# Expert 0's tokens gathered ahead of the sort, the other experts' tokens inside jobs 0 and 1

### What does this kernel compute?

```python
def moe(h, router_w, router_b, w1, w3, w2):
    t = h.reshape(b * n, d)                                   # 128 tokens of 1024, for each of two groups
    logits = (t @ router_w).astype(jnp.float32) + router_b.astype(jnp.float32)
    top_v, top_i = lax.top_k(logits, TOP_K)                   # TOP_K = 2
    wts = jax.nn.softmax(top_v, axis=-1)
    gates = jnp.sum(jax.nn.one_hot(top_i, N_EXPERTS, dtype=jnp.float32) * wts[..., None], axis=1).astype(t.dtype)
    out = gates[:, 0:1] * swiglu(t, w1[0], w3[0], w2[0])
    for e in range(1, N_EXPERTS):
        out = out + gates[:, e:e + 1] * swiglu(t, w1[e], w3[e], w2[e])
    return out.reshape(b, n, d)                               # 8 x (1024 x 3584, twice, and 3584 x 1024), float32
```

### Which lines change?

Experts are gathered in three sets instead of two halves: expert 0 alone (96 columns) ahead of job 0, experts 1 to 3 (288 columns) inside job 0, and 4 to 7 (384 columns) inside job 1. The sort, its follow-ups and the two later `take` matrices come after the copies of expert 0's gathered tokens on VectorE. On TensorE the last adaLN product goes ahead of the router's products, and the rank products stand between the two halves of the token transposes. On ScalarE the exponential of the gap goes behind the gather's copies.

```diff
-BATCH = 4
-BATCHES = EXPERTS // BATCH
+SETS = ((0, 1), (1, 4), (4, EXPERTS))
+SET_OF_NEXT = {0: 1, 1: 2}
...
-            if at_chunk:
-                for g in range(NG):
-                    turn_tokens(range(4), g)
-                turn_tokens(range(4, KT), 0)
-            turn_tokens(range(4, KT), 1)
+            if not at_chunk:
+                turn_tokens(range(4, KT), 1)
...
         ada_products(1, 10, lambda: norm_rows(3))
+        ada_products(1, 11)
         halves_at["router"] = reach()
...
         h_chunks(3, route)
-        ada_products(1, 11)
+        for g in range(NG):
+            turn_tokens(range(4), g)
         pe.wait_ge(chosen_ready, 1)
         b = bank()
         mm(b[:, 0:8], earlier, chosen[:, 0, :], True, True)
...
         mm(b[:, 8:16], ones, chosen[:, 0, :], False, True)
         mm(b[:, 16:24], ones, chosen[:, 0, :], True, False)
         done(mm(b[:, 16:24], ones, chosen[:, 1, :], False, True))
+        for g in range(NG):
+            turn_tokens(range(4, KT), g)
         pe.wait_ge(evac_done, turn[0])
...
-        def gather(batch, c, n):
-
+        def gather(r, n, c):
+
+            before, (a, b_) = len(SETS) * r + n, SETS[n]
+            bank_of_c = (6 if n else 0) + c % 2
             if c < 2:
-                pe.wait_ge(take_built, batch + 1)
+                pe.wait_ge(take_built, before + 1)
             else:
-                pe.wait_ge(hg_odd if c % 2 else hg_even, KT // 2 * batch + c // 2)
-            if batch == 0 and c % 4 == 0:
+                pe.wait_ge(hg_odd if c % 2 else hg_even, KT // 2 * before + c // 2)
+            if n == 0 and c % 4 == 0:
                 pe.wait_ge(tok_rest, 2 + c // 2)
-            if batch == 1 and c == 0:
+            if n == 2 and c == 0:
                 pe.wait_ge(aux_copied, 8)
             for g in range(NG):
                 for part in (tok_hi, tok_lo):
-                    last = mm(ps[:, c % 2, 0:BATCH * SLOTS] if batch == 0 else ps[:, 6 + c % 2, 0:BATCH * SLOTS],
-                              part[:, g, c * P:(c + 1) * P], take[:, n, g, :], g == 0 and part is tok_hi,
-                              g == NG - 1 and part is tok_lo)
+                    last = mm(ps[:, bank_of_c, 0:(b_ - a) * SLOTS], part[:, g, c * P:(c + 1) * P], take[n][:, g, :],
+                              g == 0 and part is tok_hi, g == NG - 1 and part is tok_lo)
             last.then_inc(hg_full, 1)
...
             for q in range(4):
-                if e % BATCH == 0:
-                    pe.wait_ge(hg_even, KT // 2 * batch + q + 1)
-                    pe.wait_ge(hg_odd, KT // 2 * batch + q + 1)
+                for n, (a, _b) in enumerate(SETS):
+                    if e == a:
+                        pe.wait_ge(hg_even, KT // 2 * (len(SETS) * r + n) + q + 1)
+                        pe.wait_ge(hg_odd, KT // 2 * (len(SETS) * r + n) + q + 1)
                 up(0, q)
...
-                    if s in (3, 4) and e % BATCH == 1 and e < EXPERTS - BATCH:
-                        gather(batch + 1, 4 * (s - 3) + q, e // BATCH + 1)
+                    if s in (3, 4) and e in SET_OF_NEXT:
+                        gather(r, SET_OF_NEXT[e], 4 * (s - 3) + q)
...
-                gather(BATCHES * r, c, 0)
+                gather(r, 0, c)
...
         h_tokens(tok_hi)
-        act.wait_ge(gap_ready, 1)
-        act.activation(gap_exp, gap, ACT.Exp).then_inc(gap_exp_done, 1)
 
         def round_of(r):
             for c in range(0, KT, 2):
-                hg_copy(BATCHES * r, c, 0)
+                hg_copy(r, 0, c)
+            if r == 0:
+                act.wait_ge(gap_ready, 1)
+                act.activation(gap_exp, gap, ACT.Exp).then_inc(gap_exp_done, 1)
...
         scale_rows(3)
         ada_rows_out()
-
-
+        ada_rows_out()
         b = full()
...
-        ada_rows_out()
         rest_of_tokens(0)
         rest_of_tokens(1)
...
         def build_take(n):
 
+            a, b = SETS[n]
             for g in range(NG):
-                wanted = rank[:, g, BATCH * n:BATCH * (n + 1)].rearrange("p (e o) -> p e o", o=1)
-                last = dve.tensor_tensor(take[:, n, g, :].rearrange("p (e s) -> p e s", e=BATCH),
-                                         C("slot_ids").rearrange("p (o s) -> p o s", o=1).to_broadcast([P, BATCH, SLOTS]),
-                                         wanted.to_broadcast([P, BATCH, SLOTS]), ALU.is_equal)
+                wanted = rank[:, g, a:b].rearrange("p (e o) -> p e o", o=1)
+                last = dve.tensor_tensor(take[n][:, g, :].rearrange("p (e s) -> p e s", e=b - a),
+                                         C("slot_ids").rearrange("p (o s) -> p o s", o=1).to_broadcast([P, b - a, SLOTS]),
+                                         wanted.to_broadcast([P, b - a, SLOTS]), ALU.is_equal)
             last.then_inc(take_built, 1)
...
         def gate_values():
 
+            order_experts()
+            order_of_loads()
             build_take(1)
-            order_of_loads()
+            build_take(2)
             order_choices()
             ada_mods(1, 10, 11)
             dve.wait_ge(gap_exp_done, 1)
...
-        order_experts()
         build_take(0)
         rest_of_tokens(2)
         rest_of_tokens(3)
```

More of the change, by code:

```diff
@@ L216, in _build @@
     arena = sb("arena", [P, 8192])
-    with nc.sbuf_tensor("take", [P, BATCHES, NG, BATCH * SLOTS], F32R) as take:
+    with nc.sbuf_tensor("take", [P, NG * EXPERTS * SLOTS], F32R) as take_flat:
         pass
+    take = [take_flat[:, NG * a * SLOTS:NG * b * SLOTS].rearrange("p (g s) -> p g s", g=NG) for a, b in SETS]
     prob_pair = sb("prob_pair", [P, 2, 2 * 3 * P])
@@ L911, in side_rows @@
             if n == 0:
-                pe.wait_ge(hg_even, KT // 2)
-                pe.wait_ge(hg_odd, KT // 2)
+                pe.wait_ge(hg_even, 2 * KT // 2)
+                pe.wait_ge(hg_odd, 2 * KT // 2)
                 pe.wait_ge(mods_done, 2 * 12)
@@ L924, in side_rows, with expert @@
             last.then_inc(aux_full, 1)
-        def expert(job, batch, e):
+        def expert(job, e):
             at = [0]
+            r = job // EXPERTS
             def piece(kind, s, part):
@@ L994, in round_of @@
             for c in range(KT):
-                gather(BATCHES * r, c, 0)
+                gather(r, 0, c)
             for e in range(EXPERTS):
-                expert(EXPERTS * r + e, BATCHES * r + e // BATCH, e)
+                expert(EXPERTS * r + e, e)
         round_of(0)
@@ L1207, in _, with hg_copy @@
         split_ahead(N_SPLIT)
[L1208 to L1212, removed]
+        def hg_copy(r, n, c):
+            a, b = SETS[n]
+            act.wait_ge(hg_full, KT * (len(SETS) * r + n) + c + 1)
+            act.activation(hg[:, a:b, c, :], ps[:, 6 if n else 0, 0:(b - a) * SLOTS].rearrange("p (e s) -> p e s", e=b - a),
                            ACT.Copy).then_inc(hg_even, 1)
@@ L1232, in expert @@
             for s in range(MOE_SLICES):
-                if s in (3, 4) and e % BATCH == 1 and e < EXPERTS - BATCH:
-                    hg_copy(batch + 1, 4 * (s - 3), e // BATCH + 1)
-                    hg_copy(batch + 1, 4 * (s - 3) + 2, e // BATCH + 1)
+                if s in (3, 4) and e in SET_OF_NEXT:
+                    hg_copy(job // EXPERTS, SET_OF_NEXT[e], 4 * (s - 3))
+                    hg_copy(job // EXPERTS, SET_OF_NEXT[e], 4 * (s - 3) + 2)
                 if job == 1 and s in (1, 2):
@@ L1687, in build_take, with hg_copy @@
         def build_take(n):
+            a, b = SETS[n]
             for g in range(NG):
-                wanted = rank[:, g, BATCH * n:BATCH * (n + 1)].rearrange("p (e o) -> p e o", o=1)
-                last = dve.tensor_tensor(take[:, n, g, :].rearrange("p (e s) -> p e s", e=BATCH),
-                                         C("slot_ids").rearrange("p (o s) -> p o s", o=1).to_broadcast([P, BATCH, SLOTS]),
-                                         wanted.to_broadcast([P, BATCH, SLOTS]), ALU.is_equal)
+                wanted = rank[:, g, a:b].rearrange("p (e o) -> p e o", o=1)
+                last = dve.tensor_tensor(take[n][:, g, :].rearrange("p (e s) -> p e s", e=b - a),
+                                         C("slot_ids").rearrange("p (o s) -> p o s", o=1).to_broadcast([P, b - a, SLOTS]),
+                                         wanted.to_broadcast([P, b - a, SLOTS]), ALU.is_equal)
             last.then_inc(take_built, 1)
[L1696 to L1700, removed]
+        def hg_copy(r, n, c):
+            a, b = SETS[n]
+            dve.wait_ge(hg_full, KT * (len(SETS) * r + n) + c + 1)
+            dve.tensor_copy(hg[:, a:b, c, :], ps[:, 7 if n else 1, 0:(b - a) * SLOTS].rearrange(
+                "p (e s) -> p e s", e=b - a)).then_inc(hg_odd, 1)
         def row_places():
@@ L1779, in expert @@
                     turn_g(s // 2 - 1)
-                if s in (3, 4) and e % BATCH == 1 and e < EXPERTS - BATCH:
-                    hg_copy(batch + 1, 4 * (s - 3) + 1, e // BATCH + 1)
```

(8 more changed lines are left out.)

### Where does the old version spend its time?

How to read it: one execution, slowest core, us unless ns; L and a number is a source line. 1 busy time by engine, 2 the same in 40 slices (tenths; PEclk the granted TensorE clock), 3 DMA queues, 4 the chain that set the end, 5 groups by cost and what they waited for, 6 DMA issues and landing times.

```text
span 1314.2 us, 39817 instructions
## 1 busy us (share of the span) xinstructions
PE 1224.8 (93%) x18864; PEld 884.2 (67%) x18864; DVE 355.1 (27%) x641; ACT 228.9 (17%) x307; POOL 33.3 (3%) x53
## 2 busy tenths in 40 slices
PE   5999999999989899999999999997779999999775
PEld 4899899999979766655556666664445666665343
DVE  3758664555365421101100000010001010001032
ACT  2434353333232310011000001000000000000001
POOL 1200100000010000000000000000000000000100
PEclk8899999999999799999999999999999999999899
DMA  9957778655465879999999999999999999999993
GB/s 378 370 208 279 272 297 332 259 187 193 161 253 229 335 297 412 405 412 427 424 425 426 425 425 424 426 424 427 425 427 424 425 425 417 412 414 419 424 426 157
DMA packets 44147, 470.70 MB, mean 358 GB/s; under 512 B 5140, under 2 KB 7736, under 8 KB 9544
## 3 DMA queue, kind: packets, MB, share of 16 engines
q1 hardware_dynamic: 42248, 462.85, 85.9%
q0 software_dynamic: 1392, 4.89, 1.0%
q10 hardware_dynamic: 336, 0.34, 0.1%
HBM read 463.99 MB, written 4.06 MB: 356 GB/s over the span
## 4 chain that ended last, share of the span: by engine, by line
PE 80%; DMA 16%; DVE 2%; issue 1%; ACT 0%; POOL 0%; ACTq 0%; SPq 0%; DVEq 0%; POOLq 0%
PE ps L502 79%; DMA raw<-moe_stream 14%; DMA raw<-dense_stream 2%; PE ps L515 0%; PE ps L605 0%; DMA hT<-in_final_g 0%; DVE hT L1394 0%; POOL hT L1069 0%; PE ps L682 0%; DVE tok L1834 0%; PE ps L921 0%; DVE w_lo L1306 0%; DVE hT L1398 0%; ACT w_hi L1123 0%; DVE ada_rows L1351 0%
## 5 line engine op out<-in xcount | busy, mean ns | idle before, releaser
L502 PE MATMUL ps<-raw,hg 128*32 128x256 f32 x9408 | 521.7, 381 | 26.0 <-DMA raw<-moe_stream 26.0
L502 PEld LDWEIGHTS ps<-raw,hg 128*32 128x32 f32 x9408 | 306.8, 110 | 233.4 <-DMA raw<-moe_stream 22.4
L502 PE MATMUL ps<-rnd,w_hi 128*128 128x256 f32 x1632 | 298.9, 286 | 5.5 <-DVE rnd L1406 4.2
L502 PE MATMUL ps<-raw,arena 128*32 128x256 f32 x4704 | 265.0, 384 | 21.6 <-DMA raw<-moe_stream 21.6
L502 PEld LDWEIGHTS ps<-rnd,w_hi 128*128 128x128 f32 x1632 | 255.6, 193 | 9.7 <-issue 7.5
L502 PEld LDWEIGHTS ps<-raw,arena 128*32 128x32 f32 x4704 | 155.8, 111 | 126.8 <-issue 19.8
L502 PE MATMUL ps<-rnd,w_lo 128*128 128x256 f32 x816 | 231.6, 284 | 0.0
L1761 DVE TENSOR_TENSOR arena<-ps,arena 64x768 f32<-64x768 f32 (+1 forms) x48 | 41.3, 860 | 643.9 <-ACT arena L1229 643.8
L502 PEld LDWEIGHTS ps<-rnd,w_lo 128*128 128x128 f32 x816 | 157.4, 193 | 0.0
L1306 DVE TENSOR_TENSOR w_lo<-raw,w_hi 128x2048 fp32r<-128x2048 f32 x53 | 121.2, 2291 | 111.0 <-ACT w_hi L1123 111.0
L1229 ACT ACTIVATE arena<-ps 64x768 f32<-64x768 f32 (+1 forms) x56 | 40.4, 722 | 631.7 <-PE ps L502 631.7
(11 more groups left out here) (176 smaller groups left out, 419.7 us busy)
## 6 DMA issues: line engine op xcount, KB each, us to landing
raw<-moe_stream SPq DMA_DIRECT2D x168, 2048.0 KB, 22.2
raw<-dense_stream SPq DMA_DIRECT2D x101, 1024.0 KB, 8.2
y_rows<-arena SPq DMA_DIRECT2D x20, 96.0 KB, 14.0
out<-tok SPq DMA_DIRECT2D x2, 512.0 KB, 3.2
arena<-dft_constants POOLq DMA_DIRECT2D x1, 640.0 KB, 9.6
tok<-in_x_prompt SPq DMA_DIRECT2D x1, 512.0 KB, 4.5
tok<-in_x_sample SPq DMA_DIRECT2D x1, 512.0 KB, 5.3
arena<-bias_table POOLq DMA_DIRECT2D x1, 512.0 KB, 12.8
```

Source lines behind the costliest of these rows:

```text
L502: return pe.matmul(out, lhsT, rhs, start=first, stop=last, **kw)
```

### How long did it take before?

| | before |
|---|---|
| median of 3 runs (lowest to highest) | 1316.89 us (1315.14 to 1318.36) |
| profiled execution, its span | 1314.2 us |
| PE busy | 1224.8 us (93%) |
| PE weight load busy | 884.2 us (67%) |
| DVE busy, ACT busy | 355.1 us (27%), 228.9 us (17%) |
| chain that ended last, by engine | PE 80%, DMA 16%, DVE 2% |
| granted TensorE clock, 430:440, 440:450, 450:460, 460:470 us | 0.98, 0.67, 0.67, 1.00 |
| DMA, 440:450, 450:460, 460:470, 700:800 us | 426, 403, 92, 425 GB/s |
| PE idle, 460:650, 650:700, 800:1000, 1200:1300 us | 0, 2.46, 23.2, 22.0 us |

### Faster or slower?

New time over old: 1.0060, so slower.

The change made the kernel slower: 1324.63 us (median of 4 runs, 1324.28 to 1327.47) against 1316.51 us, a ratio of 1.0060 with a 95% interval of 1.0043 to 1.0077. The prediction had been 1313.2 us, in 1310.0 to 1316.8.

A forecast was written before the change was run, and what follows sets the result against it. The prediction took the expert-weight stream, limited by the first expert's start, as the bound. Starting it about 8 us earlier, less 4.2 us of added gather and switching, gave net about 3.7 us: 1313.2 us, range 1310.0 to 1316.8.

The forecast's parts named there:

- the 8 us that were to be won ahead of job 0: Ahead of the first expert: shorter routing and a 96-column gather were to let it start about 8 us earlier.
- The start and the pace of job 0 set the end, and nothing behind makes up for it: First expert's weight stream: time saved ahead of it should reach the end, up to 13 us, less what it additionally does.
- The adaLN product fits ahead of the router, where TensorE waits for chunks of h: Head of the routing: the 2.71 us product goes ahead of the routing, where TensorE waits for chunks of h.
- The rest of the routing takes what it took, so that the rank products end near 444.8 us: Routing before the gather: should end near 444.8 us, not 448.7, with the gather starting near 446.8, 6 us earlier.
- the two terms moved away: Routing: the adaLN product (2.71 us), put ahead of it, and half of the 3.51 us of transposes, behind the rank products.
- The gather of 96 columns takes 5 to 6 us: Gather ahead of the first expert: 5 to 6 us for 96 columns, against 7.9 us for 384, much at the lower clock.
- Job 0 runs as before but for what is added: Inside the first expert: only 32 products of 288 columns and switching were counted as added, nothing else.
- The added gather costs 4.2 us, and switching: Inside the first expert: 32 products of 288 columns at 0.13 us each, 4.2 us, and switching, given no separate figure.
- Its strongest way to the other side: Gathers: a 96-column product costs as much as a 384-column one, the rest slips a microsecond or two; 1319.5 us.
- the chance of 0.08 that it gave to slower: Whole kernel: slower 0.08, against 0.59 for faster by over 0.2% and 0.33 for within 0.2%.
- the forecast gain of 3.7 us: Whole kernel: net gain of about 3.7 us, from an 8 us earlier first expert less 4.2 us of products and switching.

### Why was the prediction wrong?

The kernel became 0.6% slower because the change put 6.9 us of gather products into job 0, the first expert's, in which the weight stream waits for TensorE (362 GB/s from 460 to 600 us, 424 to 426 from there to 700), while the 8 us that were to be won ahead of job 0 shrank to 1.55. They shrank because the last adaLN product, moved ahead of the router's products, held these up and left the rest of the routing at the low clock. With the gather of experts 1 to 3 left out of job 0 (those experts reading expert 0's tokens) the kernel took 1318.05 us instead of 1324.63, a ratio of 1.0007 to the kernel before. With the last adaLN product alone put back behind the router it took 1318.59 us. With both it took 1312.09 us, 0.42% faster than the kernel before: the rest of the change, taken together, is a gain.

Point by point:

- *The start and the pace of job 0 set the end, and nothing behind makes up for it.* Right. In six of the seven kernels that were traced the time from the first product of job 1 to the end of the span is 744.5 to 745.4 us, while job 1 itself begins anywhere from 568.3 to 584.0; the seventh is 2.5 us over, with a low clock and a longer wait in its last products.
- *The adaLN product fits ahead of the router, where TensorE waits for chunks of h.* This step failed. TensorE had waited only 0.40 us there, just ahead of the router's products, and then these came one after another. The adaLN product took its place in front of them, and stopped for 2.34 us in its last part, so that the router started at 439.56 instead of 436.05 us. With 55 products added far ahead of it, the stop moved to another instruction, 127 products further in TensorE's program, with a 16 KB instruction packet starting 0.1 to 0.2 us before it in both cases. This points to TensorE having run out of instructions, in a stretch of very short products. That the packet is what it waited for is inferred from the place and the time.
- *The rest of the routing takes what it took, so that the rank products end near 444.8 us.* Failed too, by the clock: they ended at 450.78. (The old end less the two terms moved away is 448.7 - 2.71 - 1.75 = 444.2, a small slip.) Before, the adaLN product stood between the transposes and the rank products, and the clock was at 2.4 GHz from 446.40 to 449.81 us and again from 456.64. After the change the clock was at 1.2 GHz from 439.77 to 463.66 us. The router's products took 6.82 us instead of 5.28, the rank products 2.30 instead of 1.28. So the gather began at 452.24, not at 446.8. With the adaLN product put back, the router started at 435.73, the gather at 446.94 and job 0 at 451.54: the start that the prediction had counted on, 9 us ahead of the kernel before, was there, and this one move lost it. In all three kernels traced with that product in its old place the clock rose within it (at 446.40, 443.62 and 446.19 us). In the four with it ahead of the router the clock, once down, was back only in the gather where that was made four times as wide, and in job 0 in the other three. The Trainium skill, "TensorE: Matmul & The Clock Gate", What's actually happening, states that activity releases the throttle; the trace does not agree if what its records count as busy is meant, 23.59 of those 23.89 us.
- *The gather of 96 columns takes 5 to 6 us.* It took 7.0, at the low clock throughout. At a mean granted clock of 0.88, with the adaLN product put back, it took 4.6. The estimate did not say at which clock it stood.
- *Job 0 runs as before but for what is added.* Its first 4.45 us ran at 1.2 GHz, which cost 2.2 us: with the first gather made four times as wide, for nothing, the clock was back at 452.38, ahead of job 0, and job 0 took 115.7 us instead of 117.9.
- *The added gather costs 4.2 us, and switching.* This term was sized too small. The products were sized rightly, 0.13 us each; the switching was named and then given almost nothing in the sum. What a group costs beyond its products was 0.33 us, 2.6 us for the eight, and the gather 6.9. In the kernel before, the groups of 384-column products in job 1 show it too, 1.03 us for each with 0.70 of products.

The sum by the trace: -1.55 (job 0 begins) + 2.2 (its start at the low clock) + 6.9 (the gather) = +7.5 us at the end of job 0, which is where it stands (577.07 - 569.56 = 7.5); the span grew by 8.3. The remaining 0.8 us were not assigned. The prediction had -8 + 4.2 with a little switching. Its strongest way to the other side named the wrong cause for the lost head start (the 96-column product at the price of a 384-column one: it cost 0.214 us at 1.2 GHz against 0.32) but had the right shape, and the chance of 0.08 that it gave to slower was too low for a sum with three untried terms.

By these traces the forecast gain of 3.7 us was out of reach even with the adaLN product in its old place: 9.2 us ahead of job 0, less 6.9 for the gather and 1.2 for 2.32 us of job 0 at the low clock, leave 1.2 us at the end of job 0.

Two things stay open. With the adaLN product alone put back, the profiled execution ends job 0 1.2 us earlier than the kernel before, and is the fastest of ten (1315.11 us); their median is 1318.59, no faster than the kernel before. Why the others took longer is not known, as they have no trace. And what sets the moment at which the clock falls is open: 439.77 us in the changed kernel, 442.14 with the first gather widened, whose program is the same up to that gather.

### What carries over to other kernels?

Work taken off a path and put into a later stage is free only if that stage is not the one that sets the pace; here the light job that follows, after which TensorE waited 2.46 us for weights before the change, could not help, since the transfers delayed in the job before were never caught up. A few full-array products between strips of 32 columns cost some 0.33 us a group beyond the products themselves, at 288 columns and at 384, so price the groups and not only the columns, from a stretch of the old trace that has them. And before a stretch is made shorter by moving its products around, look at the granted clock on either side: what remains is not sure to run at the clock that it had.

### What was not expected of the hardware?

- TensorE stood still for 2.2 to 2.6 us within a run of very short products, waiting for nothing in the program: 2.34 us in the changed kernel, 2.57 at the same product with the gather of experts 1 to 3 left out, 2.18 after a shift of the program, by which the stop went to another instruction.
- The clock stayed at 1.2 GHz for 23.9 us while TensorE's records show it busy for 23.59 us, with router, rank, transpose and 96-column gather products and the first strips of job 0. In the kernel with the first gather widened to 384 columns it rose 1.9 us after the start of the gather, and that gather of four times the columns was no slower (6.7 against 7.0 us).
